# LayerNorm of the convolution inside the query projection, attention in token order, denominators inverted as exp(-ln), in a hybrid decoder layer on eight cores

## The diff under test

Four parts, of which the diff shows the core.

- The convolution's sums of squares are taken during the V projection, its statistics, normalization (8 channel groups in two instructions with a broadcast operand) and swish during the Q projection. Convolution taps are issued in another order.
- Queries, probabilities and masks are in token order. Blocks of keys are grouped so that one matmul serves up to 512 queries; the parts invalid on a first half are masked by `val`, in the weights of the denominator matmul. The residue-class item reads and writes at a stride of 16.
- The inverse denominator is always exp(-ln(x)) on ScalarE, and the normalization is emitted two items later. The sample head is emitted in two or three parts, inside the units of prompt attention.
- The residual input is read in 24 transfers of two channel groups into buffers of its own, the first four before attention ends; the weight pieces of the output projection are loaded at other places, and the feed-forward ring has 16 slots instead of 17.

```diff
     for hp in range(4):              # V projection
+            ln_work(hp, tt)          # hp 2: q_accum + one tap per piece; hp 3: last taps and sums
-    sqlist = [(ch, q) for ch in range(8) for q in range(3)]
     for h in range(8):               # Q projection
...
-                dst = QT.ap()[:, h, f * 512:(f + 1) * 512].rearrange("p (r m) -> p m r", r=16)[:, m0:m1, :]
-                src = banks[bi].ap()[:, a0 - t0:a1 - t0].rearrange("p (m r) -> p m r", r=16)
-                kb.emit("act", lambda: act.copy(out=dst, in_=src), reads=[bank_t[bi]], writes=[QT_t[h]])
+            kb.emit("act", lambda: act.copy(out=QT.ap()[:, h, t0:t0 + n], in_=banks[bi].ap()[:, :n]),
+                    reads=[bank_t[bi]], writes=[QT_t[h]])
+            k = h * 3 + ti
+            if k == 8:
+                for q in range(3):
+                    q_accum(7, q)
+            if k == 10:
+                for q in range(3):
+                    ln_stats_c(q)
+                for q in range(3):
+                    ln_sqrt_c(q)
+                for q in range(3):
+                    ln_norm_c(q, ALU.subtract)
+                    ln_rec_c(q)
+                    ln_norm_c(q, ALU.mult)
+                silu_q = [(q, ch) for q in range(3) for ch in range(8)]
+            if k >= 14:
+                for _ in range(3):
+                    if silu_q:
+                        ln_silu_c(*silu_q.pop(0))
...
     def cls(ap):
-        return ap.rearrange("p (r i m) -> p r i m", r=16, i=4)
+        return ap.rearrange("p (x r) -> p r x", r=16)
+
+    SEGS = [[(0, 0, 4)], [(-1, 0, 4)], [(-2, 0, 3), (3, 3, 4)], [(-4, 0, 1), (1, 1, 4)], [(-3, 0, 2), (2, 2, 4)]]
...
-            for i in range(4):
-                j = 8 + 4 * f + i - b
-                kb.emit("pe", lambda: pe.matmul(cls(bk)[:, :, i, :], KT.ap()[:, h, j * 128:(j + 1) * 128],
-                                                cls(qv)[:, :, i, :], start=True, stop=True),
+            for k, (rel, i0, i1) in enumerate(sg):
+                j = 8 + 4 * f + rel
+                kb.emit("pe", lambda: pe.matmul(bk[:, i0 * 128:i1 * 128], KT.ap()[:, h, j * 128:(j + 1) * 128],
+                                                qv[:, i0 * 128:i1 * 128], start=True, stop=True),
...
             for r in range(16):
-                kb.emit("pe", lambda: pe.matmul(bk[:, r * 32:(r + 1) * 32], kv[:, r, :],
-                                                qv[:, r * 32:(r + 1) * 32], start=True, stop=True),
+                kb.emit("pe", lambda: pe.matmul(cls(bk)[:, r, :], kv[:, r, :], cls(qv)[:, r, :],
+                                                start=True, stop=True),
...
-            if un % 2 == 0:
-                kb.emit("dve", lambda: dve.reciprocal(out=R_[ri].ap(), in_=banks[db].ap()),
-                        reads=[bank_t[db]], writes=[R_t[ri]])
-            else:
-                kb.emit("act", ... func=AF.Ln ...); kb.emit("act", ... func=AF.Exp, scale=-1.0 ...)
-            kb.emit("dve", lambda: dve.tensor_tensor(
-                out=oA.ap()[:, h, f * 512:(f + 1) * 512].rearrange("p (x r) -> p r x", r=16),
-                in0=o.rearrange("p (r x) -> p r x", r=16), in1=R_[ri].ap().rearrange("p (r x) -> p r x", r=16),
-                op=ALU.mult),
+    def att_norm(h, f):
+        kb.emit("act", lambda: act.activation(out=R_[ri].ap(), in_=banks[db].ap(), func=AF.Ln), ...)
+        kb.emit("act", lambda: act.activation(out=R_[ri].ap(), in_=R_[ri].ap(), func=AF.Exp, scale=-1.0), ...)
+        kb.emit("dve", lambda: dve.tensor_tensor(out=oA.ap()[:, h, f * 512:(f + 1) * 512], in0=banks[ob].ap(),
+                                                 in1=R_[ri].ap(), op=ALU.mult), ...)
...
-            if p["b"] == 5 and p["f"] == 1:
-                h = p["h"]
-                sample_head(h)
+            if p["b"] == 5:
+                later.append((n_ + 2, lambda p=p: att_norm(p["h"], p["f"])))
+        un, ph = n_ // 6, n_ % 6
+        if ph == 2 and un in s_at:
+            sample_S(s_at[un])
+        if ph == 5 and un in s_at:
+            sample_O(h)
+            if h < 4:
+                wo_load(1)
...
+        if n_ == 84:
+            wo_load(1)
+            for _ in range(4):
+                xr_load()
+        if n_ == 88:
+            claim([10, 11, 12, 13], sum([x.alldeps() for x in kv_t], []))
+            wo_load(4)
...
-    wo_load(9)
+    wo_load(7)
...
-    for _ in range(4):
-        xr_load()                    # xT, one channel group each, after attention
+            if dc % 2 == 1:
+                xr_load()            # xTP, two channel groups each
```

More of the change, by code:

```diff
@@ L231, in _build @@
     msam = small([128, 17 * 8], BF16, 272); msam_t = Tk("msam")
-    Es = small([128, 144], BF16, 288); Es_t = Tk("Es")
+    Es = [small([128, 144], BF16, 288) for _ in range(2)]; Es_t = [Tk("Es%d" % i) for i in range(2)]
+    val = small([128, 2, 128], BF16, 512); val_t = Tk("val")
     rc = [small([128, 1], F32, 4) for _ in range(4)]
@@ L421, in _build, with s_piece @@
     CT3 = [(0, 354), (354, 354), (708, 354)]
[L423 to L429, removed]
-    conv_taps(999, 5)
[L432 to L437, removed]
+    def s_piece(ch, q):
+        t0, n = CT3[q]
+        i0 = cacc.ap()[:, 0, t0:t0 + n] if ch == 1 else S1.ap()[:, t0:t0 + n]
+        kb.emit("dve", lambda: dve.tensor_tensor(out=S1.ap()[:, t0:t0 + n], in0=i0,
+                                                 in1=cacc.ap()[:, ch, t0:t0 + n], op=ALU.add),
+                reads=cacc_t[ch] + (cacc_t[0] if ch == 1 else [S1_t[q]]), writes=[S1_t[q]])
+    conv_taps(999, 5)
     kst = [at(TMP + i * 1376, [128, 344], F32) for i in range(4)]
@@ L476, in _build, with q_accum, ln_work @@
     vscr_t = [Tk("vscr%d" % i) for i in range(4)]
-    masks = at(SL + 12288, [128, 12, 512], BF16)
+    masks = at(SL + 16384, [128, 7, 512], BF16)
+    csq = [at(TMP + i * 9952, [128, 354], F32) for i in range(2)]
+    csq_t = [Tk("csq%d" % i, strict=True) for i in range(2)]
+    csq_rot = Rot([0, 1])
+    Q1 = at(TMP + 1440, [128, CE], F32)
+    Q1_t = [Tk("Q1_%d" % q) for q in range(3)]
+    def q_accum(ch, q):
+        t0, n = CT3[q]
+        src = cacc.ap()[:, ch, t0:t0 + n]
+        if ch == 0:
+            kb.emit("act", lambda: act.activation(out=Q1.ap()[:, t0:t0 + n], in_=src, func=AF.Square),
+                    reads=cacc_t[ch], writes=[Q1_t[q]])
+        else:
+            si = csq_rot.next()
+            kb.emit("act", lambda: act.activation(out=csq[si].ap()[:, :n], in_=src, func=AF.Square),
+                    reads=cacc_t[ch], writes=[csq_t[si]])
+            kb.emit("dve", lambda: dve.tensor_tensor(out=Q1.ap()[:, t0:t0 + n], in0=Q1.ap()[:, t0:t0 + n],
+                                                     in1=csq[si].ap()[:, :n], op=ALU.add),
+                    reads=[Q1_t[q], csq_t[si]], writes=[Q1_t[q]])
+    conv_taps(10)
+    for ch in range(1, 6):
+        for q in range(3):
+            s_piece(ch, q)
+    sqlist = [(ch, q) for ch in range(6) for q in range(3)]
+    def ln_work(hp, tt):
+        if hp == 2:
+            for _ in range(2 if tt == 0 else 1):
+                if sqlist:
+                    q_accum(*sqlist.pop(0))
+                    conv_taps(1)
+            if tt == 16:
+                conv_taps(999, 6)
+                for q in range(3):
+                    s_piece(6, q)
+                conv_taps(14)
+        if hp == 3 and tt in (12, 13, 14):
+            q_accum(6, tt - 12)
+            conv_taps(1)
+        if hp == 3 and tt == 15:
+            conv_taps(99)
+            for q in range(3):
+                s_piece(7, q)
     for hp in range(4):
@@ L516, in _build @@
             w_load(1)
+        if hp == 1:
+            vst_rot = Rot([3, 4, 5, 6])
+            for i in range(3, 7):
+                for d in slot_t[3].alldeps():
+                    vst_t[i]._addr(d)
+            v_dead = sum([k.alldeps() for k in vst_t[:3]], []) + k_dead
+            for x in csq_t + Q1_t:
+                for d in v_dead:
+                    x._addr(d)
         if hp == 2:
-            mask_t = Tk("mask", inherit=sum([slot_t[i].alldeps() for i in (3, 4, 5)], []))
+            mask_t = Tk("mask", inherit=sum([slot_t[i].alldeps() for i in (4, 5)], []))
             kb.dma("pool", [(masks.ap(), mask_d)], writes=[mask_t])
@@ new lines, in ln_sqrt_c, with ln_rec_c, ln_norm_c @@
+    def ln_sqrt_c(q):
+        t0, n = CT3[q]
+        kb.emit("act", lambda: act.activation(out=Q1.ap()[:, t0:t0 + n], in_=Q1.ap()[:, t0:t0 + n],
+                                              func=AF.Sqrt, bias=eps_c.ap()[:, 0:1]),
+                reads=[Q1_t[q], eps_t], writes=[Q1_t[q]])
+    def ln_rec_c(q):
+        t0, n = CT3[q]
+        kb.emit("dve", lambda: dve.reciprocal(out=Q1.ap()[:, t0:t0 + n], in_=Q1.ap()[:, t0:t0 + n]),
+                reads=[Q1_t[q]], writes=[Q1_t[q]])
+    def ln_norm_c(q, op):
+        t0, n = CT3[q]
+        B, Bt = (S1, S1_t) if op == ALU.subtract else (Q1, Q1_t)
+        for k in range(2):
```

(121 more changed lines are left out.)

231 lines of the change are left out of this document (103 added, 128 removed).

## The computation

```python
DILATED_PATTERNS = ((128, 1), (512, 4), (2048, 16))      # (window, dilation), 8 heads x 128

q, k, v, u = split_proj(x, w_in)                         # u = a * sigmoid(g), 1024 channels
outs, lses = zip(*[dilated_band_attention(q, k, v, d, w // d) for w, d in DILATED_PATTERNS])
w = softmax(stack(lses), axis=0)                         # patterns weighted by their denominators
o = einsum('pnth,pnthd->nthd', w, stack(outs))
c = silu(layer_norm(causal_depthwise_conv(u, w_dw) + b_dw, ln_conv_g, ln_conv_b))   # width 31
z = concatenate([o, c], axis=-1) @ w_out
h = layer_norm(DN_ALPHA * x + z, ln1_g, ln1_b)
y = layer_norm(DN_ALPHA * h + square(relu(h @ w_up)) @ w_down, ln2_g, ln2_b)
# the sample tokens do the same against cached keys and values (2048 rows)
```

## The kernel as it stood

| | |
|---|---|
| time, median of 3 runs | 1820.52 us (1820.0 to 1826.42) |
| profiled execution: its time, its span | 1825.94 us, 1824.9 us |
| spans of the eight cores | 1800.5 to 1824.9 us |
| TensorE busy | 1579.9 us (87%), 11616 matmuls |
| VectorE busy | 981.5 us (54%) |
| ScalarE busy | 451.3 us (25%) |
| mean granted TensorE clock of the slowest core | 0.931 |

### One profiled run, no edit

The page is one execution under the profiler, slowest core; times in us unless marked ns, Lnnn a source line. Parts: engine busy times, 40 slices in busy tenths (PEclk is TensorE's granted clock), DMA queues, the critical chain, the costliest instruction groups (busy, mean ns, idle before and its releaser), DMA issues.

```text
span 1824.9 us, 31522 instructions; the slowest of 8 cores (1800.5 to 1824.9 us)
## 1 busy us (share of the span) xinstructions
PE 1579.9 (87%) x11616; PEld 1088.3 (60%) x11616; DVE 981.5 (54%) x1605; ACT 451.3 (25%) x924; POOL 209.8 (11%) x325
## 2 busy tenths in 40 slices
PE   4999999998146668996899999999999999999763
PEld 2565568865135555653566666666666666666553
DVE  0589999992735552876342332423324233346776
ACT  0001222248523331555301001010010201103445
POOL 2000000000100002441000000000000000003321
PEclk9999999999567779998899999999999999999886
DMA  9694333561494428389999644444444444440111
GB/s 147 102 154 85 80 71 83 109 111 35 53 144 70 70 24 158 87 152 177 160 157 167 113 81 70 82 70 81 71 81 70 81 71 80 72 68 1 63 63 63
DMA packets 89254, 168.03 MB, mean 92 GB/s; under 512 B 24416, under 2 KB 62592, under 8 KB 88464
## 3 DMA queue, kind: packets, MB, share of 16 engines
q0 software_dynamic: 47360, 115.13, 40.8%
q1 hardware_dynamic: 41744, 50.89, 11.5%
HBM read 259.85 MB, written 38.06 MB: 163 GB/s over the span
## 4 chain that ended last, share of the span: by engine, by line
PE 72%; DMA 9%; DVE 8%; issue 5%; ACT 4%; POOL 1%; DVEq 0%; SPq 0%; ACTq 0%; POOLq 0%
PE psb L320 68%; DMA sb<-xT 4%; DMA sb<-winP 3%; DMA sb<-vscr 2%; DVE sb L927 2%; DVE sb L929 2%; DVE sb L750 1%; POOL sb L899 1%; PE psb L732 1%; ACT sb L720 1%; PE psb L673 1%; PE psb L709 1%; PE psb L738 1%; DVE sb L608 1%; DVE sb L999 1%
## 5 line engine op out<-in xcount | busy, mean ns | idle before, releaser
L320 PE MATMUL psb<-sb,sb 128*128 128x344 bf16 (+6 forms) x9952 | 1422.3, 306 | 62.0 <-DVE sb L999 35.5
L320 PEld LDWEIGHTS psb<-sb,sb 128*128 128x128 bf16 x9952 | 969.6, 99 | 515.5 <-issue 73.2
L1009 DVE TENSOR_TENSOR sb<-psb,sb 128x344 f32<-128x344 f32 (+2 forms) x400 | 199.7, 500 | 218.4 <-PE psb L320 217.7
L344 DVE SCALAR_TENSOR_TENSOR sb<-sb,sb,sb 128x1062 f32<-128x1062 bf16 (+1 forms) x300 | 306.2, 1097 | 0.0
L999 DVE TENSOR_TENSOR sb<-sb 128x344 bf16<-128x344 f32 (+2 forms) x200 | 100.7, 507 | 332.6 <-ACT sb L997 332.6
L997 ACT ACTIVATE sb<-psb 128x344 f32<-128x344 f32 (+2 forms) x200 | 87.7, 443 | 699.4 <-PE psb L320 699.4
L899 POOL TENSOR_TENSOR sb<-sb,sb 128x344 f32<-128x344 f32 (+2 forms) x105 | 89.7, 854 | 226.0 <-ACT sb L897 220.1
L732 PE MATMUL psb<-sb,sb 128*128 128x512 bf16 x96 | 46.6, 485 | 55.7 <-DVE sb L722 55.7
L720 ACT ACTIVATE sb<-psb 128x512 bf16<-128x512 f32 x96 | 56.9, 597 | 116.9 <-PE psb L709 93.1
L120 POOL DMA_DIRECT2D sb<-wupP x64 | 34.2, 534 | 372.1 <-PE psb L320 372.1
L120 POOL DMA_DIRECT2D sb<-wdnP x64 | 34.2, 534 | 359.0 <-PE psb L320 359.0
(11 more groups left out here) (90 smaller groups left out, 660.7 us busy)
## 6 DMA issues: line engine op xcount, KB each, us to landing
sb<-wupP POOLq DMA_DIRECT2D x64, 512.0 KB, 5.5
sb<-wdnP POOLq DMA_DIRECT2D x64, 512.0 KB, 5.4
sb<-winP POOLq DMA_DIRECT2D x38, 512.0 KB, 9.5
sb<-xT SPq DMA_DIRECT2D x48, 172.0 KB, 3.1
sb<-woutP POOLq DMA_DIRECT2D x16, 512.0 KB, 22.5
ks<-ck SPq DMA_DIRECT2D x8, 1020.0 KB, 67.4
vs<-cv SPq DMA_DIRECT2D x8, 1020.0 KB, 74.5
yT<-sb SPq DMA_DIRECT2D x32, 172.0 KB, 1.9
```

Source lines behind the costliest of these rows:

```text
L320: kb.emit("pe", lambda l=l, r=r, i=i: pe.matmul(out_ap, l, r, start=(i == 0), stop=(i == n - 1)), reads=extra_reads, writes=[bank_t[bank_i ...
L344: kb.emit("dve", lambda: dve.scalar_tensor_tensor(out=o, in0=i_, scalar=pch.ap()[:, ch, j:j + 1], in1=o, op0=ALU.mult, op1=ALU.add), reads ...
L1009: kb.emit("dve", lambda: dve.tensor_tensor(out=acc.ap()[:, dc, t0:t0 + n], in0=banks[bi].ap()[:, :n], in1=acc.ap()[:, dc, t0:t0 + n], op=A ...
```

## Expected

TensorE was taken to alternate between full rate and waits. Gains of 28 (value load) + 60 (attention) + 34 (output projection) = 122 us gave 1698 us, range 1662 to 1742.

## Timing with the edit

The edit saved 4.7% of the run time.

The changed kernel took 1737.51 us (median of 4 runs, 1730.41 to 1738.94) against 1823.47 us of the kernel before. The ratio is 0.953, with a 95% interval of 0.949 to 0.957: 86 us less. The prediction was 1698 us, with a range of 1662 to 1742.

What follows compares the result with a forecast made beforehand.

Steps and rivals of the forecast that it cites:

- Attention: Attention: about 50 of 55.5 us of TensorE's mask waits go, fewer instructions and a better clock give 10 more; 60 us.
- late transfers in the shorter attention: Named risk: the gain falls short if transfers, packed into a shorter attention, arrive late; no size given.
- Fewer instructions: Attention: 8 block matmuls instead of 20 per unit and side, with a granted clock better than 0.76, give 10 us.
- LayerNorm and strided values: Query projection: LayerNorm moves under it, so the strided value load starts at 460 instead of 488 us; 28 us gained.
- Start of the output projection: Output projection's start: 20.1 + 13.2 us of waiting for the residual input shrink through earlier, fewer transfers; 28 us gained.
- The later part of the projection: Output projection after its start: residual input in half as many transfers, nine weight pieces beforehand instead of seven; 6 us gained.
- Feed-forward part: Feed-forward part: stays as it is, at full rate and clock; no gain or loss.
- The strongest way to the other side: 512 matmuls of 32 columns at stride 16: 0.27 us more each, 138 us, kernel about 1836 us; slower by over 0.5%: 0.03.

## Looking back

### Why the prediction was right in direction and 39 us too low

**Main cause of the outcome.** The kernel got 86 us faster (1823.5 to 1737.5 us) mainly because VectorE no longer stops TensorE at the end of every attention head. Reciprocal (3.4 us), a strided product with the inverse denominator (2.3 us) and the sample head's mask stood one behind the other in front of the masks that TensorE needed next. With these three put back at their old place in the changed kernel, and token order and wide matmuls kept, attention from the first use of the strided values on took 169 us, against 114 with the new head end and 174 before the change, and the kernel took 52 us longer (1754.7 against 1702.8 us, both with the cache copies held back). The second part is the LayerNorm: with it behind the query projection again the kernel took 19.5 us longer (1722.3 us). On the other side, 35 us of the gain went to the cache copies: held back block by block, they let the changed kernel run in 1702.8 us.

The time lies inside the range of 1662 to 1742 us, 4.5 us from its upper end. By stage the sum was less good than that: 16 us too little for the LayerNorm and 16 us too much for the output projection cancel, which is luck, and nearly all of the distance that is left is the loss in the feed-forward part.

**Attention: about 60 us forecast, 56.8 measured. Right, for a partly wrong reason.** The prediction read TensorE's waits for masks as the part that goes, and they went (26.6 + 28.9 us before, 2.1 us for masked probabilities and none for the sample's mask after). Of the 56.8 us, 45.8 are less idle time of TensorE and 11.0 less busy time at a better clock; the forecast had 50 and 10. A risk that the prediction named, late transfers in the shorter attention, took 10.1 us back: TensorE now waits that long for the sample's cached keys and values. The prediction took the reciprocals, the strided products, the late normalization and the split sample head together; only together are they worth it. Put back singly, normalization at once with the reciprocal cost 2 us (8 us within attention) and the unsplit sample head 4 us (5.5 us within attention). Adding the strided product to the first made it 20 us, and the whole sample head behind that 52 us. The other way round, always inverting on ScalarE and normalizing two items later made the kernel before 37 us faster (1784.5 us) with nothing else changed. The products with V run three items behind the scores. As 96 items take 114 us, that is an estimated 3 to 4 us of slack: 3.4 + 0.7 us of VectorE work nearly fit into it, and TensorE then stopped for 1.9 us at most; 3.4 + 2.3 us do not. Mind what made the product slow before: only its output was walked at a stride of 16 elements. The timeline of VectorE and TensorE of the kernel before shows it at one head:

```profile
676.87 3.35 DVE L750 RECIPROCAL sb<-psb 128x512 f32<-128x512 f32 x1
...
680.32 2.31 DVE L757 TENSOR_TENSOR sb<-psb,sb 128x512 bf16<-128x512 f32 x1
682.26 1.28 DVE L722 TENSOR_TENSOR sb<-sb,sb 128x512 bf16<-128x512 bf16 x3
...
683.02 0.59 PE L732 MATMUL psb<-sb,sb 128*128 128x512 bf16 x1 [4.01 <-DVE sb L722]
683.40 0.63 PE L738 MATMUL psb<-sb,sb 128*128 128x128 bf16 x4
683.83 0.63 PE L732 MATMUL psb<-sb,sb 128*128 128x512 bf16 x1
```

Three masks wait behind the two instructions, and TensorE stands for 4.0 us. It comes back with starts 0.43 us apart for 512 columns; at full clock they are 0.22. The granted clock of this stretch was 0.76 before and 0.91 after. The Trainium skill ("TensorE: Matmul & The Clock Gate", section "Wait — 56ns, not 53.3ns?") gives 426.7 ns and about 216 ns between the starts of 512-column matmuls at 1.2 and 2.4 GHz; the trace agrees with both.

**"Fewer instructions" as a gain: wrong.** The prediction gave 10 us to a better clock and to 8 matmuls instead of 20 per unit (one head and one block of 512 queries) and side (scores, products with V). With scores and products with V cut into 128 columns again the kernel took 1705.5 against 1702.8 us and attention 114.7 against 114.1 us. Four matmuls of 128 columns take the 0.22 us of one of 512. What the clock gave by itself no run tells apart.

**LayerNorm and strided values: 28 us forecast, 43.9 measured. Mis-sized.** The load was forecast to start at 460 us and started at 461, 27 us earlier, but that it came so close is luck. The prediction let VectorE's part of the LayerNorm set the start. VectorE was through with it at 442.8 us; the load waited for the swish, which ScalarE ran from 442.7 to 460.9 us, between the last copies of the queries. From the timelines of both engines in the changed kernel:

```profile
439.58 3.18 DVE L615 TENSOR_TENSOR sb<-sb,sb 128x1416 f32<-128x1416 f32 x2
...
458.30 2.60 ACT L623 ACTIVATE sb<-sb,sb 128x316 bf16<-128x316 f32 x6
```

What was missed is that it also became shorter, 14.7 instead of 31.7 us. With the LayerNorm moved back alone, the load was issued at 488.0 us again, as before the change, and still took only 11.7 us, so its length does not hang on the LayerNorm's place. Its values were used at 499.7 us, 20 us sooner than before the change and 24 us later than after it: the two halves of the 43.9. Before, the load was issued within 4 us of seven weight pieces and two sample caches; afterwards the weight pieces are spread over attention. That this is the reason for the shorter load was only read from the times of issue; no run isolates it. The prediction also named the load alone. The swish held back the first exponentials, and so the masks, as well: with LayerNorm and swish moved back, TensorE stood 43.5 us for masked probabilities and went on at 490.6 us (490.4 before, 464.8 after the change).

**Start of the output projection: 28 us forecast, 5 measured. This step failed.** The prediction took 20.1 + 13.2 us of the chain of waits, in which the residual input was on its way, for TensorE standing still. TensorE's own timeline of the kernel before shows otherwise:

```profile
693.47 22.52 PE L320 MATMUL psb<-sb,sb 128*128 128x344 bf16 x144 [0.48 <-ACT sb L694]
716.49 2.49 PE L320 MATMUL psb<-sb,sb 128*128 128x344 bf16 x16 [0.50 <-DVE sb L957]
720.18 2.49 PE L320 MATMUL psb<-sb,sb 128*128 128x344 bf16 x16 [1.19 <-DVE sb L957]
```

It began at 693.5 us and computed ahead into six PSUM banks. Up to the statistics of its first third the projection took 49.7 us, against 44.8 afterwards. A segment of the chain says what the last instruction depended on, not which engine stood still. All TensorE's waits for that eviction were 7.9 us. The later part of the projection gained 13 us instead of 6, mostly since a wait of 12.8 us for the statistics of its last third came down to 2.6.

**Feed-forward part: no loss forecast, 32 us lost. This is the larger failed step.** The prediction said that this part "stays as it is, at full rate and clock". It named late transfers as a risk, but only as a general one, and gave them no time. TensorE now waits 43.3 us, in two pieces (16.8 and 26.4 us), for the last two of the eight up-projection pieces of the first block. The net loss is smaller, among other things since 7.7 us of waiting for ScalarE at this place are gone. All sixteen cache copies are issued within 11 us near the end of the output projection, as soon as their queue has issued the last residual input, because nothing else in the program holds them back. Before the change the last of the eight pieces was issued 22.6 us ahead of the first copy and 41.8 us ahead of the point from which this part is counted, and the pieces landed within 34.0 us. Now it is issued 0.1 us ahead of the first copy and 25.5 us ahead of that point, and lands 82.8 us after its issue. From 732 to 780 us the DMA engines are full (share 1.0, 165 GB/s) while TensorE is busy 5 of 48 us. With the copies held back, the pieces were issued at the same times and landed within 15.6 us, TensorE had no such wait and the kernel took 1702.8 us. The same edit on the kernel before gave only 7 us. The 43.3 us are those of the slowest core; the others waited 10.8 to 39.9 us for feed-forward weights. The Trainium skill ("DMA: Bandwidth & Descriptors", section "Queues, rings and completion order") says that a DMA engine goes round the queue rows that have work, one packet each. The runs agree in so far as copies on one queue slow weights that were issued ahead of them on another; in what order packets went no run shows.

**The strongest way to the other side: real, and small.** The 512 matmuls of 32 columns at a stride of 16 elements were priced at 0.27 us more each. For the scores nothing changed, 0.96 us per 16 before and after. The 16 products with V of a unit took 0.40 us before and 0.94 us after, as the changed kernel's timeline shows:

```profile
482.87 1.12 PE L800 MATMUL psb<-sb,sb 128*128 128x32 bf16 x16
483.81 0.40 PE L756 MATMUL psb<-sb,sb 128*128 128x128 bf16 x2
```

That is 0.034 us each for 256 matmuls, 9 us in all, inside the 56.8 us net; starts are counted here, 482.87 to 483.81 us in the lines. The Trainium skill ("SBUF — State Buffer", section "Door 1: The DMA port swizzle") says that PSUM is kept in lines of 8 bytes and that non-contiguous access to it slows matmuls. The direction agrees; reading the probabilities became strided at the same time, and no run tells the two apart.

### What to carry to other kernels

Add up the work that stands in front of the critical engine's next operand at a stage's end and compare it with the slack of the pipeline: parts that cost 2 and 4 us by themselves cost 52 us together with a slower product once they exceed it, and a stop that drops TensorE's clock is paid for again behind it. Before you count a segment of the chain of waits as a gain, look at the timeline of the engine that is to gain. When a stage gets shorter, look at what the next one had been given time to load, and at every transfer that nothing holds back.

### What the runs showed of the hardware that was not expected

- Matmuls of 128 columns run at the rate of those of 512: four take 0.22 us at full clock, weight loads included, and 384 more of them cost the kernel 2.7 us (1705.5 against 1702.8).
- A product of 128x512 float32 inputs to bfloat16 on VectorE, with one input in PSUM, takes 0.69 us with everything contiguous. It takes 2.3 us when only the output is walked at a stride of 16 elements (kernel before) and no more when the inputs are too (the variant with reciprocal, early normalization and strided product put back).
- Sixteen products of 32 columns take 0.40 us with contiguous and 0.94 us with strided moving operand and output. For scores, where the weights are strided in both kernels, 16 take 0.96 us either way.
- After stops of 3.3 to 4.0 us TensorE came back at half clock: 0.43 us between starts for 512 columns, in both kernels in which such stops were read.
- A 512 KB weight piece issued 0.1 us ahead of 16 MB of DRAM-to-DRAM copies on another queue took 82.8 us to land; with the copies held back the same eight pieces took 6.6 to 15.6 us.
